# Own-token products of a hybrid encoder layer: fp32 weights as they are, two contraction tiles in the two column halves of TensorE, in place of high and low fp32r parts

**Trace summary.** One profiled execution on the slowest core, in us unless ns is written; L12 is line 12 of the kernel. 1 busy time (PEld: TensorE's weight loads), 2 busy tenths in 40 slices (PEclk: granted clock), 3 DMA queues, 4 the chain that ended last, 5 costly groups with the idle time before them and its releaser, 6 DMA issues.

```text
span 666.0 us, 8021 instructions; the slowest of 8 cores (657.9 to 666.0 us)
## 1 busy us (share of the span) xinstructions
PE 581.5 (87%) x2494; PEld 429.0 (64%) x2494; DVE 528.9 (79%) x583; ACT 487.9 (73%) x629; POOL 86.3 (13%) x83
## 2 busy tenths in 40 slices
PE   5999989999999899889878999997877777787776
PEld 3678868888788688667755666665654554454444
DVE  3997478867889689886389999997877778687775
ACT  4857769778688688765477988886777767676664
POOL 3831020121205410131021000000000000000000
PEclk9999979999999899898989999998899999989998
DMA  8999958879598499999899999999999999999993
GB/s 224 311 329 341 287 183 278 249 229 283 157 329 298 152 315 328 329 317 343 287 318 336 315 329 338 309 341 336 320 341 325 317 343 319 318 349 318 330 333 140
DMA packets 56434, 198.84 MB, mean 299 GB/s; under 512 B 6296, under 2 KB 7192, under 8 KB 56392
## 3 DMA queue, kind: packets, MB, share of 16 engines
q1 hardware_dynamic: 53856, 193.22, 88.7%
q10 hardware_dynamic: 1816, 2.83, 1.6%
q0 software_dynamic: 720, 2.27, 1.4%
HBM read 197.38 MB, written 0.92 MB: 298 GB/s over the span
## 4 chain that ended last, share of the span: by engine, by line
DMA 26%; PE 15%; ACT 12%; DVE 12%; issue 8%; POOL 4%; SPq 0%; ACTq 0%; DVEq 0%; POOLq 0%
DMA raw_first<-in_w_gate_up 8%; ACT w_hi L1145 7%; DMA raw_first<-in_w_down 6%; PE acc L653 5%; DVE w_lo_first L1490 4%; PE acc L654 4%; DMA raw_queries<-in_w_gate_up 3%; DMA raw_tokens<-in_w_gate_up 3%; DMA raw_values<-in_w_gate_up 3%; DMA raw_keys<-in_w_down 3%; PE acc L641 1%; PE acc L642 1%; PE acc L643 1%; POOL sq L526 1%; POOL rs L520 1%
## 5 line engine op out<-in xcount | busy, mean ns | idle before, releaser
L1490 DVE TENSOR_TENSOR w_lo_first<-raw_first,w_hi 128x1024 fp32r<-128x1024 f32 x214 | 260.6, 1237 | 64.2 <-ACT w_hi L1145 63.6
L1145 ACT ACTIVATE w_hi<-raw_first 128x1024 fp32r<-128x1024 f32 x214 | 219.9, 1053 | 55.2 <-DMA raw_first<-in_w_gate_up 11.9
L653 PE MATMUL acc<-w_hi,x2T 128*128 128x512 f32 x368 | 160.4, 436 | 39.1 <-DVE w_lo_first L1490 12.4
L653 PEld LDWEIGHTS acc<-w_hi,x2T 128*128 128x128 f32 x368 | 71.3, 194 | 100.9 <-issue 53.5
L641 PE MATMUL acc<-w_hi,xT 128*128 128x512 f32 x256 | 106.8, 417 | 9.9 <-DVE xT L1170 9.8
L643 PE MATMUL acc<-w_hi,xT 128*128 128x512 f32 x256 | 103.3, 404 | 0.0
L642 PE MATMUL acc<-w_lo_first,xT 128*128 128x512 f32 x224 | 91.3, 407 | 0.0
L641 PEld LDWEIGHTS acc<-w_hi,xT 128*128 128x128 f32 x256 | 50.1, 196 | 24.0 <-issue 8.1
L1490 DVE TENSOR_TENSOR w_lo_keys<-raw_keys,w_hi 128x1024 fp32r<-128x1024 f32 x44 | 54.4, 1251 | 13.7 <-ACT w_hi L1145 13.4
L654 PE MATMUL acc<-w_lo_first,x2T 128*128 128x512 f32 x156 | 63.2, 405 | 0.0
L643 PEld LDWEIGHTS acc<-w_hi,xT 128*128 128x128 f32 x256 | 50.0, 195 | 12.0
(11 more groups left out here) (267 smaller groups left out, 932.5 us busy)
## 6 DMA issues: line engine op xcount, KB each, us to landing
raw_first<-in_w_in SPq DMA_DIRECT2D x78, 512.0 KB, 8.4
raw_first<-in_w_gate_up SPq DMA_DIRECT2D x77, 512.0 KB, 18.9
raw_keys<-in_w_gate_up SPq DMA_DIRECT2D x28, 512.0 KB, 19.0
raw_first<-in_w_out SPq DMA_DIRECT2D x22, 512.0 KB, 13.1
raw_first<-in_w_down SPq DMA_DIRECT2D x21, 512.0 KB, 19.2
raw_window<-in_w_gate_up SPq DMA_DIRECT2D x19, 512.0 KB, 18.7
raw_values<-in_w_gate_up SPq DMA_DIRECT2D x14, 512.0 KB, 18.7
raw_tokens<-in_w_gate_up SPq DMA_DIRECT2D x12, 512.0 KB, 18.4
```

What stands on the lines that cost most here:

```text
L653: pe.matmul(bank(g)[:, :], x, hi[:, k, :], start=n == 0, stop=False)
L1145: act.activation(w_hi[:, c % RING], raw_of(c), ACT.Copy).then_inc(hi_ready, KT)
L1490: dve.tensor_tensor(lo_of(c), raw_of(c), w_hi[:, c % RING].bitcast(F32), ALU.subtract).then_inc(lo_ready, KT)
```

**Old kernel.**

- median of three runs: 669.96 us
- profiled execution: 667.82 us
- its span, slowest core (7): 666.0 us
- spans of the eight cores: 657.9 to 666.0 us
- mean granted clock of TensorE, core 7: 0.972
- busy: PE, PEld, DVE, ACT, POOL: 581.5, 429.0, 528.9, 487.9, 86.3 us
- DMA traffic of the core: 198.84 MB, mean 299 GB/s
- chain that ended last: DMA, PE, ACT, DVE, issue, POOL: 26, 15, 12, 12, 8, 4%

**Task.**

```python
h = rmsnorm(x, attn_norm)
q, k, v, xr, yr = split(h @ w_in)                 # 5 x 1024 columns
o_attn = rmsnorm(diff_attention(q, k, v, rel_bias, lam), da_subln) * (1 - lam_init)
o_rnn = rmsnorm(rg_lru_branch(xr, ...) * gelu(yr), rnn_out_norm)
x = x + concatenate([o_attn, o_rnn]) @ w_out       # 2048 x 2048
x = x + memory_cross_attention(rmsnorm(x, xattn_norm), mem, ...)   # xq, xk, xv, xo
g, u = split(rmsnorm(x, ffn_norm) @ w_gate_up)     # 2 x 5632 columns
x = x + (silu(g) * u) @ w_down                     # 5632 x 2048
```

**Modification.** Own chunks are used as they arrive. No high and low part of them is made; TensorE waits for the load alone. The stationary operand is the fp32 tile of 64 columns, the moving one is the raw chunk, both in full fp32. Tile k = 0 goes to partitions 0 to 63 of the bank, tile k = 1 to partitions 64 to 127, so the two tiles of a chunk are in the two column halves of the array; the later step with `two` adds the halves as it added the parts. Wide chunks are computed as before; the ring `w_hi` now counts wide chunks only (`WIDE_AT`). The stationary tiles `xo`, `oT`, `x2T`, `xoT`, `hT` are fp32 and half as large, written by one instruction where there were two or three: `xo` by GpSimd (gain times x), `oT`, `xoT` by ScalarE from PSUM (the recurrent half by VectorE), `x2T` and `hT` by VectorE. The memory that comes free holds two more slots from chunk 103 on (`split`) and six in place of three for `window`.

```diff
-             "values": (PV_C[1] + 18, 2), "gated": (PV_C[1] + 19, 1), "tokens": (KMT_C + 20, 2),
-             "mixed": (LAST["o3"] + 20, 2), "window": (LAST["xv"] + 22, 3)}
+             "values": (PV_C[1] + 18, 2), "gated": (PV_C[1] + 19, 1), "split": (LAST["v1"] + 24, 2), "tokens": (KMT_C + 20, 2),
+             "mixed": (LAST["o3"] + 20, 2), "window": (LAST["xv"] + 22, 6)}
...
+WIDE_AT = {c: n for n, c in enumerate(c for c, (g, _) in enumerate(ORDER) if g in WIDE)}
...
-                pool.wait_ge(x_lo, KT * (j + 1))
+                if j == 0:
+                    pool.wait_ge(cols_in, 16)
+                pool.wait_ge(x_in[j], 16)
                 at = slice(KT * j, KT * (j + 1))
-                pool.tensor_copy(xT[:, at, S:LO], xT[:, at, LO + OWN:XW].bitcast(F32)).then_inc(x_own, 1)
+                pool.tensor_tensor(xo[:, at, :], srcT[:, at, OWN:S], colr("attn_norm", KT * j, KT, T), ALU.mult).then_inc(x_own, 1)
...
             def own(g, i, c):
-                hi, lo = w_hi[:, c % RING], lo_of(c)
+
                 tiles = GROUPS[g][2]
+                pe.wait_ge(loaded[SLOT[c]], 16 * (USE[c] + 1))
                 for k in range(KT):
                     n = KT * i + k
-                    ready(g, i, c, k)
-                    x = stationary(g, tiles[n])
-                    pe.matmul(bank(g)[:, :], x, hi[:, k, :], start=n == 0, stop=False)
-                    mm = pe.matmul(bank(g)[:, :], x, lo[:, k, :], start=False, stop=n == len(tiles) - 1)
+                    mm = pe.matmul(bank(g)[k * T:(k + 1) * T, :], stationary(g, tiles[n]), raw_of(c)[:, k, :],
+                                   start=i == 0, stop=n >= len(tiles) - KT)
                 return mm
...
-                act.wait_ge(loaded[SLOT[c]], 16 * (USE[c] + 1))
-                if c >= RING:
-
-                    act.wait_ge(w_used, c - RING + 1)
...
+                if c in WIDE_AT:
+                    n = WIDE_AT[c]
+                    act.wait_ge(loaded[SLOT[c]], 16 * (USE[c] + 1))
+                    if n >= RING:
+
+                        act.wait_ge(w_used, before[n - RING] + 1)
...
+                        act.activation(w_hi[:, n % RING], raw_of(c), ACT.Copy).then_inc(hi_ready, KT)
...
-                    dve.tensor_tensor(yT[:, :, :], yT[:, :, :], colr("rnn_out_norm", 0, RT, T), ALU.mult).then_inc(y_gained, 1)
-                if c == RBC_C + LEAD + 1:
-                    dve.wait_ge(r_hi, 1)
-                    dve.tensor_tensor(oT[:, RT:KD, T:2 * T], yT[:, :, :], oT[:, RT:KD, 0:T].bitcast(F32), ALU.subtract).then_inc(r_lo, 1)
+
+                    dve.wait_ge(mem_hi, KD)
+                    dve.wait_ge(mem_lo, KD)
+                    dve.wait_ge(mem_sq, KC)
+                    dve.tensor_tensor(oT[:, RT:KD, :], yT[:, :, :], colr("rnn_out_norm", 0, RT, T), ALU.mult).then_inc(r_ready, 1)
...
-                dve.tensor_tensor(xg[:, n % 2], xres[:, at, :], colr("xattn_norm" if n < 4 else "ffn_norm", 4 * j, 4, T), ALU.mult)\
+                dve.tensor_tensor(x2T[:, at, :], xres[:, at, :], colr("xattn_norm" if n < 4 else "ffn_norm", 4 * j, 4, T), ALU.mult)\
                    .then_inc(gained, 1)
...
-                else:
-                    dve.wait_ge(hi_ready, KT * (c + 1))
-                    dve.tensor_tensor(lo_of(c), raw_of(c), w_hi[:, c % RING].bitcast(F32), ALU.subtract).then_inc(lo_ready, KT)
+                elif c in WIDE_AT:
+                    n = WIDE_AT[c]
+                    dve.wait_ge(hi_ready, KT * (n + 1))
+                    dve.tensor_tensor(lo_of(c), raw_of(c), w_hi[:, n % RING].bitcast(F32), ALU.subtract).then_inc(lo_ready, KT)
```

More of the change, by code:

```diff
@@ L306, in build @@
             memT = [sb("memT0", [P, 4, KT, S], on=early)]
-        x2T, xoT = sb("x2T", [P, KD, 2 * T], F32R), sb("xoT", [P, XH, 2 * T], F32R)
-        sq, xg, x_sum = sb("sq", [P, KD, T]), sb("xg", [P, 2, 4, T]), sb("x_sum", [P, 2, T])
+        x2T, xoT = sb("x2T", [P, KD, T]), sb("xoT", [P, XH, T])
+        sq = sb("sq", [P, KD, T])
+        slots("split", ctx)
         with ExitStack() as early:
@@ L452, in _ @@
                 elif SLOT[c] == ("gated", 0):
-                    sp.wait_ge(r_lo, 1)
+                    sp.wait_ge(r_ready, 1)
+                elif SLOT[c] == ("split", 0):
+                    sp.wait_ge(mem_hi, KD)
+                    sp.wait_ge(mem_lo, KD)
+                    sp.wait_ge(mem_sq, KC)
                 elif SLOT[c] == ("tokens", 0):
@@ L608, in needs @@
                     if i == 0:
-                        pe.wait_ge(r_lo, 1)
+                        pe.wait_ge(r_ready, 1)
                     if i >= KC // 2:
@@ L934, in recurrent @@
                         act.activation(yT[:, HALF * i:HALF * (i + 1), :], split(to[:, 0:4 * T]), ACT.Gelu_apprx_tanh).then_inc(free, 1)
[L935 to L939, removed]
             def heads(c):
@@ L992, in heads @@
                     if c == OT_C[i] + LEAD:
-                        to, _ = take(("ot", i))
-                        act.activation(oT[:, 4 * i:4 * i + 4, 0:T], split(to[:, 0:4 * T]), ACT.Copy, scale=dc(C_SUB)).then_inc(o_hi, 1)
+                        to, free = take(("ot", i))
+                        act.activation(oT[:, 4 * i:4 * i + 4, :], split(to[:, 0:4 * T]), ACT.Copy, scale=dc(C_SUB)).then_inc(free, 1)
             def cross(c):
@@ L1022, in cross @@
                 if c == XO_C + LEAD:
-                    to, _ = take(("xpv",))
-                    act.activation(xoT[:, :, 0:T], split(to[:, 0:4 * T]), ACT.Copy).then_inc(xo_hi, 1)
+                    to, free = take(("xpv",))
+                    act.activation(xoT[:, :, :], split(to[:, 0:4 * T]), ACT.Copy).then_inc(free, 1)
             def stream(n):
@@ L1369, in heads @@
                         add_eps(f"o{i}", 1.0 / P)
-                    if c == OT_C[i] + LEAD:
-                        to, free = take(("ot", i))
-                        dve.wait_ge(o_hi, i + 1)
-                        at = slice(4 * i, 4 * i + 4)
-                        dve.scalar_tensor_tensor(out=oT[:, at, T:2 * T], in0=split(to[:, 0:4 * T]), scalar=dc(C_SUB),
-                                                 in1=oT[:, at, 0:T].bitcast(F32), op0=ALU.mult, op1=ALU.subtract).then_inc(free, 1)
             def cross(c):
@@ L1403, in cross @@
                     dve.tensor_scalar(vm[:, 1], acc[b][:, :], factor("mem", 1), None, ALU.mult).then_inc(acc_free[b], 1)
-                if c == XO_C + LEAD:
-                    to, free = take(("xpv",))
-                    dve.wait_ge(xo_hi, 1)
-                    dve.tensor_tensor(xoT[:, :, T:2 * T], split(to[:, 0:4 * T]), xoT[:, :, 0:T].bitcast(F32), ALU.subtract).then_inc(free, 1)
             def residual(n):
@@ L1446, in steps @@
                             residual(n)
-                        if c == (x + LEAD + 2 if n < 3 else x + 5):
-                            residual_lo(n)
                 if c == SS2_C + 4:
```

86 lines of the change are left out of this document (34 added, 52 removed).

**Effect.** Run time went down by 1.0%.

The changed kernel takes 663.65 us (median of 4 runs, 661.62 to 664.84) against 669.88 (668.83 to 672.21): a ratio of 0.9899, with a 95% interval of 0.9863 to 0.9935. Measured again on another chip it was 0.994 (0.9919 to 0.9962). So it is faster, by 0.4 to 1.4%. The forecast was 663. Executions in which the cores of one die ran at a lower clock and took longer are left out of all times given here.

What follows compares the result with a forecast made beforehand. TensorE was taken to bound the front, weight transfers the rest from 246 us. Span 666.0 - 2.3 (front) - 1.8 (hole) - 2.4 (end) = 659.5, plus 1.8 around it = 661.3; with runs' median 2.1 higher, 663 us, range 650 to 678.

Steps and rivals of the forecast that it cites:

- The passage, 0.35 us, and 0.07 less for an own chunk: Front: entering and leaving half-array form adds 35 x 0.35 = 12.2 us; 43 own chunks save 3.0; net 9.2 us more.
- rivals 3 and 4: Own chunks' halves: start strictly in program order, 678 us, 8%; or do not overlap at 512 columns, 749 us, 6%.
- The stalls and the half clock go, 11.5 us: Front: TensorE's waits and the lower clock behind them vanish, 6.9 + 3 + 1.6 = 11.5 us less.
- all four waits: Front: TensorE's waits on `ss` (3.0 us), `diag` (2.1), `rs` (1.1) and `two_w` (0.7) all go, 6.9 us.
- Other edits, taken at nothing: Smaller edits, including GpSimd multiplying `xo` where it copied, counted as 0; the multiply at worst 11 us.
- the gain of the front: Front, up to 246 us: ends 2.3 us earlier, bounds +9.2 and -14.5.
- The hole, 1.8 us: DMA gap at 318 to 324 us closes through two more slots and a shorter chain: 1.8 us less, bounds 0 and 3.
- The end, 2.4 us: Last chunk: TensorE starts at its landing, without copy and difference first: 2.4 us less, bounds 0 and 3.1.
- the 7 us given for the last stretch: End of the kernel: last landing to end takes 7 us instead of 8.7.
- The rate of the last stage: Weight stream after the front: DMA share stays 1.00 at 327 GB/s.
- rivals 1 and 5: Last stage: transfers speed up to 335 GB/s, 653 us, 10%; or clock stays at 1.2 GHz, up to 712 us, 5%.
- Rival 2: Front: passages cost as counted, but stalls stay because they hang on GpSimd and transfers; 675 us, 13%.

Runs made afterwards that it cites:

- the second trace of after: The changed kernel itself, unaltered, measured again on another chip as a control: 661.64 us, ratio 0.994.
- the work put back: Changed kernel, but every own chunk's ScalarE copy and VectorE difference are made again and waited for, while TensorE uses the raw chunk: 670.48 us, ratio 1.0048.
- a slower TensorE: Kernel before the change, plus one matmul of zeros in each of the 32 own chunks of chunks 8 to 71 (7.4 us): 670.37 us, ratio 1.0027.

**Why the prediction was right in the total and wrong in its sum.**

- *The passage, 0.35 us, and 0.07 less for an own chunk.* Right: 0.28 more for a lone chunk. The halves ran at once at 512 columns (rivals 3 and 4 fall: the second half starts 7 ns behind the first, so the rule of "Part 3: Packing small matmuls — row/col tiling" in the Trainium skill's "TensorE: Matmul & The Clock Gate" did not decide here). Where small steps stand beside the chunk it is 0.11 to 0.29, and 0.26 in the mean of the 28 places of the front that can be set against each other, from one wide chunk to the next with no wait. `o0` and `o1` have four passages, not three. That makes 32 x 0.26 + 4 x 0.35 - 11 x 0.07 = 8.9 us, where 9.2 was predicted.
- *The stalls and the half clock go, 11.5 us.* About right in size, and right in its reason only in part. From chunk 7 to chunk 97 TensorE takes 207.6 us instead of 209.3 (means of the cores) with 8.9 us more to do, so some 10.6 went. The records show 8.7 of that: waits fall from 7.5 to 1.4 us, and 5.1 us a core at the lower level, half of it lost, go on all cores (in the second trace of after one core has it again). But with the work put back only 3 to 5 us return, and a slower TensorE takes about 5 of 7.4 us of stalls away by itself. The two costs that the sum added are not independent: the passages fill part of the stalls. Also not all four waits went: `rs`, which ends on GpSimd, stays at 0.9 us over the cores.
- *Other edits, taken at nothing.* This step failed, and with it the gain of the front. The multiply of `xo` on GpSimd was bounded by its own time, 11 us at worst, and taken at 0; what it cost was VectorE's time beside it: chunk 7 came 1.9 us later, about two thirds of it by the multiply's place. 8.9 - 10.6 + 1.9 is about 0: the front ends where it ended, at 245.9 us, instead of 2.3 earlier.
- *The hole, 1.8 us.* It closed, for another reason than the slots, and was worth less: the landing follows chunk 97 by 407.2 us, before by 407.6, so 0.4; with the work and the holes back it is 406.7 where the other kernels on that chip have 405.2 to 405.3, so 1.4. A core's idle time is taken up by others in part. In the kernel before, from 318 to 324 us (each core counted from its own start), core 7 drew 218 GB/s and core 1 drew 388; the eight together drew 2387, against 2616 and 2786 in the 6 us before and after.
- *The end, 2.4 us.* Right as a mean: from landing to the last matmul 0.9 us instead of 3.4. On the slowest core it was 3.1 (8.6 to 5.5), with the lower clock level in the 8.6; the 7 us given for the last stretch did not follow from its own 8.7 - 2.4 = 6.3.
- *The rate of the last stage.* 328 against 327 GB/s, so rivals 1 and 5 fall. Rival 2 falls: the stalls did not stay (7.5 to 1.4 us), and the front did not end 9.2 us later.

For the slowest core: front 0.2 (chunk 97 at 247.3 and 247.1), stream 0.4 (landing 657.34 to 656.78, front taken off), end 3.1, in all 3.7 us.

**What to carry to other kernels.**

Delays and stalls on one engine do not add: before adding the price of a new cost to the price of an old wait, ask whether the first fills the second, and try the old kernel with the engine slowed by that much. An instruction moved to GpSimd is to be priced by what VectorE does in the same microseconds, not by its own length. A rarer change of form is to be counted in the trace and not in the order of the chunks, as a small step between two chunks undoes it (11 instead of 16, 2 instead of 8). A hole in one core's stream was worth less than its idle time: 0.4 to 1.4 us, where 1.8 were counted.

**What the runs showed of the hardware.**

VectorE and GpSimd held each other up, each until the other's instruction was done: 2.31 us instead of 1.21 for the difference behind a sum of GpSimd, 1.38 instead of 0.58 for GpSimd's multiply behind the difference. Two full fp32 matmuls of 64 stationary and 512 moving columns in the two column halves ran at once (starts 7 ns apart, the next pair 0.48 us later); a visit to that form cost 0.35 us. Of one core's idle DMA time the others took up a part (218 and 388 GB/s on two cores in the same 6 us of their spans, 2387 on all eight against 2616 and 2786 beside it).
